# Order of work in two attention mixers: pooled products, sums and query parts moved, masks added last, heads turned sooner

## What was changed

In the first mixer:

- the four pooled products run after the first of the four stretches of the value projection, and the running sums after the second (before: after all four, and after the third);
- q's parts take chunks 0, 1, 4 and 5 of the buffers xh and xl, which are free after the second stretch; before, both parts lay in xl, which is free after all four. The split of q and of the pooled result stands ahead of the weight splits of tiles 6 and 7, and the split of tile 7's second kind follows the attention units;
- the output projection is begun for the pooled chunks in banks A[2] and A[3] before and after the turning of the attention output.

In both mixers the mask's product comes last in a unit, and covers the diagonal blocks alone. In the second mixer the low parts of the latents and the mean squares come before the rotation angles on VectorE; the first four heads use banks X and VectorE alone, and wait for 8 of the 14 evacuations; three weight splits move into the attention units.

```diff
-                   q=(xl[:, 0:4, :], xl[:, 4:KC, :]), ...
+                   q=[x[:].rearrange("p (a c) s -> p a (c s)", a=2)[:, :, 0:2 * S] for x in (xh, xl)], ...
+        def by_vector(i):
+            return i < 4 or i % 2 == 0
         def wait_head(eng, i):
-            eng.wait_ge((qk_out_v, qk_out_a)[i % 2], i // 2 + 1)
+            n = sum(by_vector(j) == by_vector(i) for j in range(i + 1))
+            eng.wait_ge(qk_out_v if by_vector(i) else qk_out_a, n)
+        def head_bank(i):
+            return X[i % 2] if i < 4 else A[2 + i % 2]
# TensorE
-            def w_out(name, between=None):
+            def w_out(name, between=None, early=None):
...
+                if early:
+                    for i in range(4):
+                        wait_part(i)
+                        for q in (2, 3):
+                            part(i, q)
+                        if i == 1:
+                            early()
                 for i in range(6):
                     wait_part(i)
-                    for q in range(4):
+                    for q in range(2 if early and i < 4 else 4):
                         last = part(i, q)
...
+            def diagonal(n, name, t):
+                w, count = (t + 1) * P, 4 // (t + 1)
+                block = masks_r[name][:, 3 * P:4 * P].unsqueeze(1).to_broadcast([P, count, P])
+                return mm(G[n % 2][:, :].rearrange("p (l s) -> p l s", s=w)[:, :, t * P:w], ident_r, block, start=False,
+                          stop=True)
# scores_full (second mixer), and in the same way scores3 (first mixer)
-                mm(G[n % 2][:, :].rearrange("p (l s) -> p l s", s=w), ident_r, whole_mask(mask, t), start=True, stop=False)
                 for l, h_ in enumerate(heads):
                     q, k = pairs(h_)
-                    last = mm(..., start=False, stop=l == len(heads) - 1)
-                last.then_inc(unit_s, 1)
+                    mm(..., start=l == 0, stop=False)
+                diagonal(n, mask, t).then_inc(unit_s, 1)
# fox_mixer, TensorE
                 for i, e in enumerate(ROWS["fox"]):
                     rows("fox", e, [[[A[0]], [A[1]]]], seen, KC)
                     if i == 0:
...
+                        pooled()
-                    if i == 2:
+                    if i == 1:
                         pe.wait_ge(event("fox_logf"), 1)
                         running_sums(...)
-                for g in range(4):
-                    ... four pooled products
...
-                pe.wait_ge(row_out, 1)
...
+                    if n == 1:
+                        pe.wait_ge(row_out, 1)
...
-                turn_out("fox", fox["o"], 4, 4)
-                w_out("fox")
+                w_out("fox", early=lambda: turn_out("fox", fox["o"], 4, 4))
# mla_mixer, TensorE
-                pe.wait_ge(event("mla_b_out"), 14)
+                pe.wait_ge(event("mla_b_out"), 8)
                 pe.wait_ge(event("mla_roped"), 1)
...
-                        if i >= 2:
+                        if i == 4:
+                            pe.wait_ge(event("mla_b_out"), 14)
+                        elif i in (2, 3) or i >= 6:
                             wait_head(pe, i - 2)
# fox_mixer, ScalarE
-                prep("fox", 6, (0, 1))
-                prep("fox", 7, (0, 1))
                 act.wait_ge(event("fox_sums"), 1)
                 ... decay
+                wait_half(act, "fox", *ROWS["fox"][1][:2])
+                ... high parts of q and of the pooled result
+                prep("fox", 6, (0,))
+                A_(fox["e"][:, 0:1], fox["nz"][:, 0:1], ACT.Exp)
+                prep("fox", 6, (1,))
+                prep("fox", 7, (0,))
                 wait_rows(act, "fox")
-                ... high part of q
                 ... v
-                ... high parts of the pooled result
                 ... units
                 split_out("fox", 4)
+                prep("fox", 7, (1,))
# mla_mixer, ScalarE
-                    if g == 3:
-                        prep("mla", 3, (2,))
-                    if g == 4:
-                        prep("mla", 4, (0,))
...
-                heads_out(0, 4)
                 for n in range(-2, UNITS["mla"]):
...
+                    if n == 1:
+                        prep("mla", 3, (2,))
+                    if n == 4:
+                        prep("mla", 4, (0,))
# fox_mixer, VectorE
-                prep("fox", 6, (0, 1))
-                prep("fox", 7, (0, 1))
                 ... decay, low parts of q and of the pooled result
+                prep("fox", 6, (0, 1))
+                prep("fox", 7, (0,))
                 ... units
                 split_out("fox", 4)
+                prep("fox", 7, (1,))
# mla_mixer, VectorE
                 prep("mla", 2, (0, 1))
+                ... low parts of the latents (mla_c_lo), then mean squares (mx_ready)
                 ... rotation angles (mla_ang)
-                ... mean squares, then low parts of the latents
...
-                prep("mla", 2, (2,))
...
                 for n in range(-2, UNITS["mla"] + 1):
...
-                    if n == 1:
+                    if n == 0:
+                        prep("mla", 2, (2,))
+                    if n == 2:
                         prep("mla", 3, (2,))
-                    if n == 4:
+                    if n == 5:
                         prep("mla", 4, (0,))
```

More of the change, by code:

```diff
@@ L401, in blocks_program @@
         fox = dict(u=cut(arena, 0, 4, UP), s1=cut(arena, 1088, 4, UP), s2=cut(arena, 2176, 4, UP),
-                   q=(xl[:, 0:4, :], xl[:, 4:KC, :]), q_in=cut(arena, 3264, 4, S), k_in=cut(arena, 4288, 4, S),
+                   q=[x[:].rearrange("p (a c) s -> p a (c s)", a=2)[:, :, 0:2 * S] for x in (xh, xl)], q_in=cut(arena, 3264, 4, S), k_in=cut(arena, 4288, 4, S),
                    k=([x[:].rearrange("p a (b s) -> p (a b) s", b=2) for x in (hidh, hidl)],
@@ L1046, in scores_full, with scores3 @@
                 w = (t + 1) * P
-                mm(G[n % 2][:, :].rearrange("p (l s) -> p l s", s=w), ident_r, whole_mask(mask, t), start=True, stop=False)
                 for l, h_ in enumerate(heads):
                     q, k = pairs(h_)
-                    last = mm(G[n % 2][:, l * w:(l + 1) * w], q[:, t * P:(t + 1) * P], k[:, 0:w], start=False,
-                              stop=l == len(heads) - 1)
-                last.then_inc(unit_s, 1)
-            def scores3(name, n, mask, pairs, rows_of=None):
+                    mm(G[n % 2][:, l * w:(l + 1) * w], q[:, t * P:(t + 1) * P], k[:, 0:w], start=l == 0, stop=False)
+                diagonal(n, mask, t).then_inc(unit_s, 1)
+            def scores3(name, n, mask, pairs, rows_of):
                 t, heads = unit_of(name, n)
@@ L1059, in scores3 @@
                 w = (t + 1) * P
-                mm(G[n % 2][:, :].rearrange("p (l s) -> p l s", s=w), ident_r, whole_mask(mask, t), start=True, stop=False)
                 for l, h_ in enumerate(heads):
                     o = G[n % 2][:, l * w:(l + 1) * w]
-                    if rows_of:
-                        mm(o, pick_r[:, h_:h_ + 1].to_broadcast([P, P]), rows_of[:, 0:w], start=False, stop=False)
+                    mm(o, pick_r[:, h_:h_ + 1].to_broadcast([P, P]), rows_of[:, 0:w], start=l == 0, stop=False)
                     qh, ql, kh, kl = pairs(h_)
                     at = slice(t * P, (t + 1) * P)
-                    last = mm3(o, qh[:, at], ql[:, at], kh[:, 0:w], kl[:, 0:w], False, l == len(heads) - 1)
-                last.then_inc(unit_s, 1)
+                    mm3(o, qh[:, at], ql[:, at], kh[:, 0:w], kl[:, 0:w], False, False)
+                diagonal(n, mask, t).then_inc(unit_s, 1)
             def turn_out(name, o, first, chunks):
@@ L1098, in fox_mixer, with pooled @@
                 seen = [0]
+                def pooled():
+                    pe.wait_ge(event("fox_diff"), 1)
+                    pe.wait_ge(small_landed, SMALL_COUNT)
+                    for g in range(4):
+                        pe.wait_ge(tlin_out, tl[0] - 3 + g)
+                        mm(TB[g][:, 0:S], fox["pw"][:, g, :], fox["diff"][:, g, :], start=True, stop=True
+                           ).then_inc(event("fox_pooled"), 1)
                 for i, e in enumerate(ROWS["fox"]):
@@ L1115, in fox_mixer @@
                 pe.wait_ge(o_lo, 4)
-                pe.wait_ge(row_out, 1)
                 def pairs(h_):
                     c, odd = h_ // 2, h_ % 2
-                    return fox["q"][0][:, c, :], fox["q"][1][:, c, :], fox["k"][0][odd][:, c, :], fox["k"][1][odd][:, c, :]
+                    at = (0, 1, 4, 5)[c]
+                    return xh[:, at, :], xl[:, at, :], fox["k"][0][odd][:, c, :], fox["k"][1][odd][:, c, :]
                 for n in range(-2, UNITS["fox"] + 1):
@@ L1176, in turn_heads @@
                     for i in range(first, first + count):
-                        if i >= 2:
+                        if i == 4:
+                            pe.wait_ge(event("mla_b_out"), 14)
```

(39 more changed lines are left out.)

## What the kernel has to compute

```python
def pool_fox_mixer(h, w_in, b_forget, w_pool, pool_scale, w_out):   # first mixer
    proj = h @ w_in                       # u (pooled), q, k, v (8 heads of 64), f_logit
    y_pool = pool_mixer(u, w_pool, pool_scale)          # 4 groups of 128
    cum_log_f = jnp.cumsum(jax.nn.log_sigmoid(f_logit), axis=1)
    y_fox = blocked_attention(q, k, v, 64 ** -0.5, 1, cum_log_f)    # causal
    return jnp.concatenate([y_pool, y_fox], axis=-1) @ w_out

def mla_mixer(h, cos, sin, w_in, q_norm, kv_norm, w_q_b, w_kv_b, w_out):   # second mixer
    c_q, c_kv, k_rope = split(h @ w_in)                 # 256, 128, 32
    q = rms_norm(c_q, q_norm) @ w_q_b                   # 16 heads of 64 + 32 (rotated)
    kv = rms_norm(c_kv, kv_norm) @ w_kv_b               # 16 heads of 64 (k) + 64 (v)
    y = blocked_attention(rope(q), [k, rope(k_rope)], v, 96 ** -0.5, 64)
    return y @ w_out
```

## The kernel as it stood

| | |
|---|---|
| median of three runs | 2078.39 us |
| the profiled execution: time, span | 2074.11 us, 2072.2 us |
| granted clock of TensorE, mean | 0.99 |
| TensorE products, busy | 1999.1 us, 96% of the span |
| VectorE, busy | 1202.5 us, 58% |
| ScalarE, busy | 1005.5 us, 49% |
| GpSimd, busy | 61.0 us, 3% |
| chain that ended last | PE 92%; DVE 3%; ACT 3% |

### Its profile

One profiled execution on the slowest core, in us unless ns is written; L12 is line 12 of the kernel. 1 busy time (PEld: TensorE's weight loads), 2 busy tenths in 40 slices (PEclk: granted clock), 3 DMA queues, 4 the chain that ended last, 5 costly groups with the idle time before them and its releaser, 6 DMA issues.

```text
span 2072.2 us, 26090 instructions
## 1 busy us (share of the span) xinstructions
PE 1999.1 (96%) x9878; PEld 1670.0 (81%) x9878; DVE 1202.5 (58%) x1800; ACT 1005.5 (49%) x1556; POOL 61.0 (3%) x70
## 2 busy tenths in 40 slices
PE   7999989999999899998999998999999999899999
PEld 5888978888888688887888887788887888788887
DVE  5555646556555556555655654755575555676554
ACT  5444545445444655443544435644475444455442
POOL 1000300000000000000000000000000000200000
PEclk9999999999999999999999999999999999899999
DMA  9555426554654226554555343555456552206550
GB/s 316 189 188 188 143 84 201 190 190 135 230 188 165 102 72 203 182 182 163 197 186 185 123 138 107 203 182 182 163 164 223 187 197 102 82 1 217 187 184 21
DMA packets 239912, 338.90 MB, mean 164 GB/s; under 512 B 5495, under 2 KB 205342, under 8 KB 239694
## 3 DMA queue, kind: packets, MB, share of 16 engines
q1 hardware_dynamic: 239134, 336.15, 48.1%
q0 software_dynamic: 496, 1.23, 0.2%
q10 hardware_dynamic: 192, 0.30, 0.0%
HBM read 336.61 MB, written 1.05 MB: 163 GB/s over the span
## 4 chain that ended last, share of the span: by engine, by line
PE 92%; DVE 3%; ACT 3%; POOL 1%; issue 1%; DMA 1%; SPq 0%; ACTq 0%; DVEq 0%; POOLq 0%
PE A L490 10%; PE A L491 10%; PE A L492 10%; PE G L490 10%; PE G L492 10%; PE G L491 10%; PE X L490 8%; PE X L492 8%; PE X L491 8%; PE A L1037 2%; DVE wl L486 1%; PE G L820 1%; PE A L774 1%; PE X L820 1%; PE X L1024 1%; POOL st L683 1%
## 5 line engine op out<-in xcount | busy, mean ns | idle before, releaser
L486 DVE TENSOR_TENSOR wl<-raw,wh 128x1024 fp32r<-128x1024 f32 x557 | 658.5, 1223 | 164.0 <-ACT wh L477 163.5
L477 ACT ACTIVATE wh<-raw 128x1024 fp32r<-128x1024 f32 x557 | 564.5, 1056 | 179.6 <-PE A L492 128.1
L490 PE MATMUL G<-wh,xh 128*128 128x512 f32 (+1 forms) x816 | 324.5, 398 | 10.1 <-DVE xl L2027 9.4
L491 PE MATMUL G<-wl,xh 128*128 128x512 f32 (+1 forms) x816 | 318.8, 391 | 0.0
L492 PE MATMUL G<-wh,xl 128*128 128x512 f32 (+1 forms) x816 | 318.8, 391 | 0.0
L490 PE MATMUL X<-wh,xh 128*128 128x512 f32 x672 | 265.8, 396 | 0.9 <-DVE wl L486 0.9
L492 PE MATMUL X<-wh,xl 128*128 128x512 f32 x672 | 262.1, 390 | 0.0
L491 PE MATMUL X<-wl,xh 128*128 128x512 f32 x672 | 261.7, 389 | 0.0
L490 PEld LDWEIGHTS G<-wh,xh 128*128 128x128 f32 x816 | 154.2, 189 | 42.0 <-issue 10.1
L492 PEld LDWEIGHTS G<-wh,xl 128*128 128x128 f32 x816 | 154.1, 189 | 32.7
L491 PEld LDWEIGHTS G<-wl,xh 128*128 128x128 f32 x816 | 154.4, 189 | 30.1
(11 more groups left out here) (420 smaller groups left out, 2722.3 us busy)
## 6 DMA issues: line engine op xcount, KB each, us to landing
raw<-in_ffn_w_in SPq DMA_DIRECT2D x88, 1024.0 KB, 6.8
raw<-in_ffn_w_gate SPq DMA_DIRECT2D x44, 1024.0 KB, 5.5
raw<-in_ffn_w_up SPq DMA_DIRECT2D x44, 1024.0 KB, 7.5
raw<-in_ffn_w_down SPq DMA_DIRECT2D x44, 1024.0 KB, 6.2
raw<-in_ffn_w_out SPq DMA_DIRECT2D x44, 1024.0 KB, 7.0
raw<-in_a_w_in SPq DMA_DIRECT2D x12, 1024.0 KB, 6.6
raw<-in_ab_w_in SPq DMA_DIRECT2D x8, 1024.0 KB, 7.1
raw<-in_kv_w SPq DMA_DIRECT2D x6, 1024.0 KB, 6.9
```

The costliest lines, as they stand in the source:

```text
L477: nc.scalar.activation(hi, r, ACT.Copy).then_inc(hi_done[u], 1)
L486: nc.vector.tensor_tensor(lo, r, hi.bitcast(F32), ALU.subtract).then_inc(lo_done[u], 1)
L490: nc.tensor.matmul(o, sh, rh, start=start, stop=False)
L491: nc.tensor.matmul(o, sh, rl, start=False, stop=False)
```

## A guess before measuring

TensorE, busy 96% of the span, was the bound, so only its idle stretches and own work could shrink. First mixer 4.7 us plus second 5.8 us made 10.5 us off 2078.4: 2067.9 us, range 2063 to 2073 us.

## Measured

Run time stayed within half a per cent, down by 0.47%.

The changed kernel took 2068.30 us (median of 5 runs, 2067.38 to 2069.19) against 2078.39 us before (median of 5 runs); the ratio is 0.9953, 95% interval 0.9938 to 0.9967, so it is faster by 0.5%. The forecast was 2067.9 us.

What follows compares the result with a forecast made beforehand.

Steps and rivals of the forecast that it cites:

- Second mixer, latents' low parts ahead of the angles: Second mixer: the 3.55 us wait ends 2.7 us sooner, perhaps 1.8 us of half clock spared, about 1.6 us lost again.
- Second mixer, heads turned after 8 evacuations instead of 14: Second mixer, before the heads: turning them on 8 evacuations instead of 14 removes the 2.87 us wait.
- Second mixer, masks and splits in the units: Second mixer's attention units: eight masks of half width give 0.8 us; three weight splits entering the units cost 0.8 us.
- First mixer, up to the third unit: First mixer: scores can start as the projection ends; third unit waits about 2.5 us for the first exponents; net 3.8 us.
- the step that failed: First mixer, after the third unit's wait: the net 3.8 us was counted with no clock loss behind that wait.
- Net 3.8 us: First mixer: gain from earlier splits and scores, after the third unit's expected wait of about 2.5 us.
- the output projection is begun early: First mixer's end: beginning the output projection early hides the 0.74 us wait.

## Looking back

### Why the prediction was right in its sum, and wrong in the first mixer

The main cause of the 10 us is the second mixer. With its part of the change alone the kernel took 2068.66 us, 0.42% less than the kernel before (2077.07 us beside it), and the traces show this mixer 7.1 us shorter (92.94 to 85.80 us). With the first mixer's part alone it took 2073.79 us, 0.1% less, and in the trace of the whole change the first mixer is only 1.6 us shorter (98.97 to 97.42 us). The forecast gave 5.8 us to the second mixer and 4.7 us to the first. The sum came out right because one was taken too low and the other too high. That the forecast of 2067.9 us lies 0.4 us from the measured 2068.30 us is luck beyond that: the two mixers give 8.7 us in the traces against 10.5 us forecast, and stages that were not touched differ by 1 to 3 us between traces, longer where the granted clock is lower (one stretch took 319.9 us at 0.99 in the trace before, 321.9 us at 0.98 in the one after and 322.6 us at 0.97 in a third kernel's).

Point by point:

- **Second mixer, latents' low parts ahead of the angles.** Forecast: 2.7 us of the wait, 1.8 us of clock, and 1.6 us lost again at the fifth of the 14 products that make q, k and v, which waits for an evacuation on ScalarE, so 2.9 us. The trace shows the wait fall from 3.55 to 1.04 us, the granted clock at 1.00 behind it, and 1.26 us lost at the fifth product. Putting the old order back alone made the mixer 3.7 us longer, with the wait of 3.55 us and 4.0 us at granted clock 0.50 back. The mechanism was right and the size somewhat low.
- **Second mixer, heads turned after 8 evacuations instead of 14.** Forecast: 2.87 us of waiting removed. They were removed, but the count alone is worth half: with the count of 14 put back alone TensorE waited 1.28 us and the mixer was 1.5 us longer. The rest is read from the traces and was not run by itself: two weight splits of 1.06 us each had left ScalarE's list among the evacuations, and the last one ended 1.6 us after TensorE's last product of this part began, where it had been 3.2 us. The forecast counted these splits only as a cost where they went.
- **Second mixer, masks and splits in the units.** Forecast: 0.8 us for narrower masks against 0.8 us for three splits. With whole masks put back alone the mixer was 0.8 us longer, and from the first scores to the last value products it then took 33.31 us (717.16 to 750.47), the same as before the change (725.51 to 758.82), though the units now hold two splits more on ScalarE and one more on VectorE. The masks were sized right; the splits cost nothing that shows there. The three pieces put back one at a time (3.7, 1.5 and 0.8 us) make 6.0 of the 7.1 us; the rest was not isolated.
- **First mixer, up to the third unit.** Forecast: scores as the projection ends, a wait of about 2.5 us in the third unit, net 3.8 us. Measured: scores 4.9 us sooner against the mixer's start, a wait of 3.02 us, and the third unit 3.8 us sooner. That step was right in its mechanism and its net; the wait was 0.5 us longer than forecast, which earlier scores and quicker first two units (2.3 us instead of 4.1 us) nearly made up.
- **First mixer, from there on: the step that failed.** The forecast wrote "Net 3.8 us", as if the units ran at the speed they had before; it gave the granted clock behind the new wait no term. But the new wait of 3.02 us was followed by TensorE at the 1.2 GHz level, as the old one of 4.76 us had been, and for longer (some 6.9 us at half clock against 3.2 us): from the third unit to the last value products the trace after has 15.59 us at mean clock 0.78 where the trace before has 12.52 us at 1.00. That took 3.1 us of the 3.8 us back. With the 0.9 us gained behind it, where the output projection is begun early, 1.6 us were left of the 4.7 us forecast. When the two weight splits ahead of the first maxima were moved into the units, the wait fell to 0.61 us, the clock stayed at 1.00, the mixer took 92.27 us, 6.7 us less than before, and the kernel took 2062.15 us. So some 2.7 us of the 3.1 are the clock (15.59 against 12.89 us for the same stretch).

A rule of the Trainium skill bears on that step. Its page "TensorE: Matmul & The Clock Gate" (Terms) puts the penalty of a throttled stretch at its time multiplied by 1 − K/N, half of it at 4/8. By that rule the mean of 0.78 over 15.7 us, which is 6.9 us at half clock, costs an estimated 3.5 us. The traces have 3.1 us more than before for the same 109 products, and 2.7 us more than with the two splits moved into the units, so they agree roughly.

With the first mixer's part alone the kernel gained 2.3 us, not 1.6, with an interval (0.2 to 4.2 us) that holds both. Its trace has the same 3.02 us wait, but behind it a mean clock of 0.88 over 14.0 us, and this mixer took 95.77 us, 3.2 us less than before; against that, its unchanged second mixer took 1.1 us more. How long the stretch at half clock lasts changed from trace to trace, and no run here settles by what. The Trainium skill, "TensorE: Matmul & The Clock Gate" (Part 1), says that the number of slow products at a kernel's start is run-variable, since it depends on the phase of the activity monitor at that moment. Whether that is also what differs behind a wait, no run here shows.

### What to carry to other kernels

Work that is moved out of one wait into another place ahead of a hand-over can build a new wait there; count the other engines' lists from the new place on, and look at what the engine at the end of the chain does after each wait that is left, since here a wait of 3 us cost nearly as much again by the clock (2.7 us). Splits or copies that no one needs yet belong behind the first maxima of a pipeline of units, not ahead of them: in the units of the first mixer they cost well under a microsecond (12.89 us with two of them on each of two engines, against 12.52 us before, where the mask products were wider). When a kernel's total varies by as much as a change is worth, measure stages between fixed instructions.

### What the runs showed of the hardware that was not expected

- The granted clock after one and the same wait was not the same in each trace. After the 2.87 us wait before the second mixer's heads it stayed at 1.00 in the trace before, and had a mean of 0.76 over 7.2 us with the first mixer's part alone. A wait of 2.79 us in the first mixer, with the whole masks put back, stood in a stretch of 22 us at a mean of 0.84.
- A stretch of some 1600 products that no kernel changed lasted 320 us in the trace before and 322 us in the trace after; the 109 products of the first mixer's units took 12.6, 12.9, 14.0 or 15.7 us, at a mean granted clock of 1.00, 1.00, 0.88 and 0.78.
- A mask product over 256 columns and behind the scores, instead of 512 columns and ahead of them, shortened its unit by 0.12 us (2.87 to 2.75 us); TensorE had no wait there.
